# A split-precision decoder trunk: the dense layer's last halves by token tile, its last two chunks swapped, the next layer's first projection chunk by token tile

## What was changed

- The dense layer's chunks end with gate 5, up 5, down 4, down 5.
- Down 4's first half runs for both tiles. Then unit 5 is transposed, and down 4's second half and both halves of down 5 run for tile 0, then for tile 1. Tile 0's new transposes (of layer 1's norm) are issued ahead of tile 1's last half.
- The split parts of unit 5 and the high part of the last weight half have buffers of their own.
- Layer 1's first projection chunk runs whole for tile 0, then tile 1's transposes, then whole for tile 1. Its two low parts have buffers of their own. VectorE makes them before and after the addition of tile 0 to x.
- 14 idle-filling transposes at the start of layer 1 are gone.
- The wait of ScalarE on slot 3 stands inside the rounding of that chunk.

```diff
+DENSE_CHUNKS[-3:-1] = [DENSE_CHUNKS[-2], DENSE_CHUNKS[-3]]
...
 # ScalarE, layer 1
                 if L > 0:
                     projection_rounded(1)
-                    residual_squares(2 * L)
-                for t in range(NT):
+                for t in range(NT):
+                    if L > 0:
+                        residual_squares(2 * L, (t,))
                     for h in range(2):
                         bank_read(act_e, (L, "norm1", t, h))
...
 # VectorE
-                normed_turned(L, "norm1", 0)
-                tokens_remainder(0, 0)
-                normed_turned(L, "norm1", 1)
-                tokens_remainder(1, 0)
+                if L == 0:
+                    ...
+                else:
+                    weights_remainder(0)
+                    add_dense(0)
+                    weights_remainder(1)
+                    residual_scaled(2 * L, 0)
+                    normed_turned(L, "norm1", 0)
+                    tokens_remainder(0, 0)
+                    add_dense(1)
+                    tokens_remainder(0, 1)
+                    residual_scaled(2 * L, 1)
+                    normed_turned(L, "norm1", 1)
+                    tokens_remainder(1, 0)
+                    tokens_remainder(1, 1)
...
+                        if swapped and q == 2 * len(chunks) - 3:
+                            hidden(len(widths) - 1, q - 2)
...
 # TensorE
+            def project_first_by_tile(L):
+                rows = KD // 2
+                for t in range(NT):
+                    if t > 0:
+                        turned_norm(L, (t,))
+                    ...
+                    for half in range(2):
+                        pe.wait_ge(in_hi_ready, L * IN_HALVES + half + 1)
+                        pe.wait_ge(n_lo_ready, 4 * L + 2 * t + half + 1)
+                        ... 8 products with the high weights
+                        pe.wait_ge(in_lo_ready, L * IN_HALVES + half + 1)
+                        ... 4 products with the low weights
...
             def mixers(L):
-                if L > 0:
-                    keep_busy(14, 0)
-                turned_norm(L)
+                if L == 0:
+                    turned_norm(L)
+                else:
+                    project_first_by_tile(L)
...
-                    if T > 1 and m == len(chunks) - 1:
+                    if T > 1 and m == len(chunks) - 2:
+                        products(2 * m, kind, u, 0)
+                        turn_hidden(u + 1)
                         for t in tiles:
-                            for half in range(2):
-                                products(2 * m + half, kind, u, half, (t,))
-                        continue
+                            products(2 * m + 1, kind, u, 1, (t,))
+                            pe.wait_ge(a_lo_ready, n0 + (u + 2) * T)
+                            products(2 * m + 2, kind, u + 1, 0, (t,))
+                            if t == tiles[-1]:
+                                before_last_tile()
+                            products(2 * m + 3, kind, u + 1, 1, (t,))
+                        break
```

More of the change, by code:

```diff
@@ L240, in trunk, with rounded_half @@
         h_lo = m_lo
+        last_w = DENSE_GROUPS[-1][1]
+        a_hi_last, a_lo_last = (nc.alloc_sbuf_tensor_at(name, [P, NT, last_w], F32R, offset=xT_at + 4 * (KD * SEQ + n * NT * last_w))
+                                for n, name in enumerate(("a_hi_last", "a_lo_last")))
+        w_hi_last = rounded("w_hi_last", [P, last_w * D // (2 * P)], TMP0)
+        def rounded_half(q, last):
+            return w_hi_last if last else w_hi[q % SPLIT_BUFS]
+        in_lo_first = [nc.alloc_sbuf_tensor_at("in_lo_first0", [P, SLOT // 2], F32R, offset=xT_at),
+                       rounded("in_lo_first1", [P, SLOT // 2], PROJ0 + 2 * SLOT)]
         g_hi = [[rounded(f"g_hi{t}{h}", [P, KD // 2, P], PROJ0 + t * IN_COLS + c0) for h, c0 in ((0, SBQ), (1, NQ))]
@@ L762, in projection_rounded @@
                         projection_half_used(act_e, L, j - 2)
+                    if L > 0 and j == 0:
+                        act_e.wait_ge(lo_ready, 2 * DENSE_IN_SLOT_3 + 2)
                     src, w = projection_half(L, j)
@@ L777, in mixer_inputs_0 @@
                     read_out(key, xT[:, 0:4, P * t:P * t + P], ps[:, bank(key), :].rearrange("p (j q) -> p j q", j=4))
-                if L > 0:
-                    act_e.wait_ge(lo_ready, 2 * DENSE_IN_SLOT_3 + 2)
                 projection_rounded(0)
@@ L952, in turned @@
                         w = widths[u]
-                        nc.scalar.copy(a_hi[:, t if T > 1 else u % 2, 0:w], ps[:, turn_bank(t), 0:w]).then_inc(a_hi_ready, 1)
+                        to = a_hi_last if T > 1 and u == len(widths) - 1 else a_hi
+                        nc.scalar.copy(to[:, t if T > 1 else u % 2, 0:w], ps[:, turn_bank(t), 0:w]).then_inc(a_hi_ready, 1)
                 for m, (kind, u) in enumerate(chunks):
@@ L975, in ffn_rounded_parts @@
                             turned(len(widths) - 1)
-                        nc.scalar.copy(w_hi[q % SPLIT_BUFS][:, 0:w], src[:, w * half:w * half + w]).then_inc(hi_ready, 1)
+                        to = rounded_half(q, T > 1 and q == 2 * len(chunks) - 1)
+                        nc.scalar.copy(to[:, 0:w], src[:, w * half:w * half + w]).then_inc(hi_ready, 1)
                         for step in extra.get(q, ()):
@@ L1194, in latent_heads, with add_dense @@
                 V.tensor_tensor(x2, r[:, 2], r[:, 3], ALU.add).then_inc(mla_ready, 1)
+            def add_dense(t):
+                dve.wait_ge(dense_done, 1)
+                if t == NT - 1:
+                    dve.wait_ge(half_done, DENSE_HALVES)
+                for h in range(2):
+                    v = x[:, t, 512 * h:512 * h + 512]
+                    ins = V.tensor_tensor(v, v, ps[:, 4 + 2 * t + h, :], ALU.add)
+                ins.then_inc(x_dense, 1)
             def mixers(L):
-                for t in range(NT):
-                    residual_scaled(2 * L, t)
                 if L == 0:
+                    for t in range(NT):
+                        residual_scaled(2 * L, t)
                     setup_gains()
@@ L1204, in tokens_remainder, with weights_remainder @@
                     V.tensor_tensor(n_lo[v], hT[v], n_hi[v].bitcast(F32), ALU.subtract).then_inc(n_lo_ready, 1)
-                normed_turned(L, "norm1", 0)
-                tokens_remainder(0, 0)
-                normed_turned(L, "norm1", 1)
-                tokens_remainder(1, 0)
+                def weights_remainder(j):
+                    src, w = projection_half(L, j)
+                    dve.wait_ge(in_hi_ready, L * IN_HALVES + j + 1)
+                    to = in_lo_first[j] if L > 0 and j < 2 else in_lo[j % 2]
+                    V.tensor_tensor(to[:, 0:w], src, in_hi[j % 2][:, 0:w].bitcast(F32), ALU.subtract).then_inc(in_lo_ready, 1)
+                if L == 0:
[8 more added lines that the diff above has]
+                    residual_scaled(2 * L, 0)
+                    normed_turned(L, "norm1", 0)
+                    tokens_remainder(0, 0)
+                    add_dense(1)
+                    tokens_remainder(0, 1)
+                    residual_scaled(2 * L, 1)
+                    normed_turned(L, "norm1", 1)
+                    tokens_remainder(1, 0)
+                    tokens_remainder(1, 1)
                 for j in range(IN_HALVES):
@@ L1214, in mixers @@
                         turned_mixer_inputs(L, 0)
[L1215 to L1219, removed]
+                    if L == 0 or j > 1:
+                        weights_remainder(j)
+                    if (L, j) == (0, 0):
                         tokens_remainder(0, 1)
@@ L1467, in turned @@
                         dve.wait_ge(a_hi_ready, n + 1)
-                        V.tensor_tensor(a_lo[:, b, 0:w], ps[:, turn_bank(t), 0:w], a_hi[:, b, 0:w].bitcast(F32),
+                        last = T > 1 and u == len(widths) - 1
+                        hi, lo = (a_hi_last, a_lo_last) if last else (a_hi, a_lo)
+                        V.tensor_tensor(lo[:, b, 0:w], ps[:, turn_bank(t), 0:w], hi[:, b, 0:w].bitcast(F32),
                                         ALU.subtract).then_inc(a_lo_ready, 1)
+                swapped = chunks[-2][0] == "down"
                 def hidden(u, q):
@@ L1492, in ffn_remainders @@
                         before_kind, before_u = chunks[used // 2] if used >= 0 else (None, None)
-                        if before_kind == "up" and used % 2 == 1:
+                        if before_kind == "up" and used % 2 == 1 and not (swapped and before_u == len(widths) - 1):
                             hidden(before_u, used)
+                        if swapped and q == 2 * len(chunks) - 3:
+                            hidden(len(widths) - 1, q - 2)
                         if before_kind == "gate" and used % 2 == 0 and before_u > 0:
@@ L1499, in ffn_remainders @@
                         dve.wait_ge(hi_ready, q0 + (q + 1))
```

(62 more changed lines are left out.)

## What the kernel has to compute

```
for layer in range(2):
    h = rmsnorm(x, mix_norm[layer])
    proj = h @ w_in[layer]                  # 1024 -> 5560 columns
    ... three token mixers, gates, output projection ...
    x = x + merged @ w_out[layer]
    h = rmsnorm(x, ffn_norm[layer])
    if layer == 0: x = x + (silu(h @ w_gate) * (h @ w_up)) @ w_down
    else:          x = x + moe_swiglu(h, ...)
```

## Where the time went without the edit

| quantity | value |
|---|---|
| median of 3 runs (range) | 1716.35 us (1716.24 to 1717.5) |
| the profiled execution's span | 1715.0 us |
| TensorE busy | 1666.8 us, 97% of the span |
| VectorE busy | 1284.4 us, 75% |
| ScalarE busy | 1011.1 us, 59% |
| GpSimd busy | 164.7 us, 10% |
| chain that ended last, TensorE's share | 85% |
| layer 1's projection chunks, 2 MB each, issue to landing | 7.4 us (median of 19) |

### Its profile

How to read it: one execution, slowest core, us unless ns; L and a number is a source line. 1 busy time by engine, 2 the same in 40 slices (tenths; PEclk the granted TensorE clock), 3 DMA queues, 4 the chain that set the end, 5 groups by cost and what they waited for, 6 DMA issues and landing times.

```text
span 1715.0 us, 19206 instructions
## 1 busy us (share of the span) xinstructions
PE 1666.8 (97%) x7860; PEld 1321.9 (77%) x7860; DVE 1284.4 (75%) x1138; ACT 1011.1 (59%) x929; POOL 164.7 (10%) x184
## 2 busy tenths in 40 slices
PE   9998999999999899999999999999999999999998
PEld 7766757888787566678888888888888888888886
DVE  5666556444556664678998988988989989989887
ACT  4434444433434444357777777777777777777774
POOL 1127300000001570000000000000000000000002
PEclk9999999999999999989999999999999999999999
DMA  9443246453454414779999999999999999999992
GB/s 311 164 147 131 71 187 249 164 183 121 147 190 159 154 52 146 274 274 377 359 381 380 369 381 377 356 389 377 364 385 377 366 384 360 379 381 368 377 374 95
DMA packets 205781, 475.11 MB, mean 277 GB/s; under 512 B 7131, under 2 KB 21057, under 8 KB 205688
## 3 DMA queue, kind: packets, MB, share of 16 engines
q1 hardware_dynamic: 201908, 462.76, 74.1%
q0 software_dynamic: 2624, 9.44, 1.5%
q10 hardware_dynamic: 1156, 1.61, 0.3%
HBM read 468.01 MB, written 5.79 MB: 276 GB/s over the span
## 4 chain that ended last, share of the span: by engine, by line
PE 85%; DVE 9%; ACT 2%; issue 2%; DMA 1%; POOL 1%; DVEq 0%; ACTq 0%
PE ps L2150 60%; PE ps L1807 5%; PE ps L2081 3%; PE ps L1814 3%; DVE w_lo L1500 2%; PE ps L1760 2%; PE ps L2179 2%; PE ps L1775 1%; PE ps L1777 1%; PE ps L1776 1%; ACT w_hi L976 1%; PE ps L1914 1%; PE ps L1858 1%; PE ps L2101 1%; PE ps L1947 1%
## 5 line engine op out<-in xcount | busy, mean ns | idle before, releaser
L1500 DVE TENSOR_TENSOR w_lo<-arena,w_hi 128x2048 fp32r<-128x2048 f32 (+1 forms) x366 | 828.8, 2274 | 178.0 <-ACT w_hi L976 177.1
L976 ACT CAST w_hi<-arena 128x2048 fp32r<-128x2048 f32 (+1 forms) x366 | 694.1, 1897 | 225.0 <-PE ps L2150 224.9
L2150 PE MATMUL ps<-w_hi,e_hi 128*128 128x512 f32 x896 | 356.7, 398 | 0.0
L2150 PE MATMUL ps<-w_hi,e_lo 128*128 128x512 f32 x896 | 350.9, 392 | 0.0
L2150 PE MATMUL ps<-w_lo,e_hi 128*128 128x512 f32 x896 | 241.4, 391 | 0.0
L2150 PEld LDWEIGHTS ps<-w_lo,e_hi 128*128 128x128 f32 x896 | 168.3, 188 | 37.1
L2150 PEld LDWEIGHTS ps<-w_hi,e_lo 128*128 128x128 f32 x896 | 168.5, 188 | 35.3
L2150 PEld LDWEIGHTS ps<-w_hi,e_hi 128*128 128x128 f32 x896 | 168.4, 188 | 35.0
L2150 PE MATMUL ps<-w_hi,a_hi 128*128 128x512 f32 x532 | 167.9, 397 | 3.0 <-DVE a_lo L1468 3.0
L2150 PE MATMUL ps<-w_hi,a_lo 128*128 128x512 f32 x532 | 165.5, 392 | 0.0
L2150 PE MATMUL ps<-w_lo,a_hi 128*128 128x512 f32 x532 | 142.2, 391 | 0.0
(11 more groups left out here) (353 smaller groups left out, 1955.7 us busy)
## 6 DMA issues: line engine op xcount, KB each, us to landing
arena<-in_moe_w_gate_dram SPq DMA_DIRECT2D x56, 2048.0 KB, 10.5
arena<-in_moe_w_up_dram SPq DMA_DIRECT2D x56, 2048.0 KB, 10.4
arena<-in_moe_w_down_dram SPq DMA_DIRECT2D x56, 2048.0 KB, 9.8
arena<-in_w_in_dram SPq DMA_DIRECT2D x19, 2048.0 KB, 7.4
arena<-in_dense_w_gate_dram SPq DMA_DIRECT2D x5, 2048.0 KB, 7.7
arena<-in_dense_w_up_dram SPq DMA_DIRECT2D x5, 2048.0 KB, 7.7
arena<-in_dense_w_down_dram SPq DMA_DIRECT2D x5, 2048.0 KB, 7.7
arena<-in_nsa_cmp_w_dram SPq DMA_DIRECT2D x4, 2048.0 KB, 8.4
```

The costliest lines, as they stand in the source:

```text
L976: nc.scalar.copy(w_hi[q % SPLIT_BUFS][:, 0:w], src[:, w * half:w * half + w]).then_inc(hi_ready, 1)
L1500: V.tensor_tensor(w_lo[q % SPLIT_BUFS][:, 0:w], src[:, w * half:w * half + w], w_hi[q % SPLIT_BUFS][:, 0:w].bitcast(F32), ALU.subtract).th ...
L2150: ins = mm(out_, lhs, rhs, start=(opening and k == 0 and n == 0), stop=(closing and k == rows - 1 and n == len(which) - 1))
```

## Measured

Run time stayed within half a per cent, down by 0.25%.

| | before | after |
|---|---|---|
| median | 1716.3 us (10 runs, 1714.1 to 1720.0) | 1712.0 us (10 runs, 1710.2 to 1713.7) |
| ratio of times | | 0.9975, 95% interval 0.9967 to 0.9982 |
| span of the profiled execution | 1715.0 us | 1711.7 us |

The kernel is 4.3 us faster, 3.1 to 5.7 us by the interval. The predicted 1711.3 us is 0.7 us off.

A forecast was written before the change was run, and what follows sets the result against it. TensorE was taken to bound the kernel and starve where the layers meet; 2.9 us of idle time, 1.7 us of clock and some tenths made 5.0 us, giving 1711.3 us, range 1708.5 to 1714.0 us.

The forecast's parts named there:

- 7.8 us as lost before the change: Where the layers meet: idle TensorE time of about 4.6 and 1.49 us, plus 1.7 us by the lowered clock.
- three waits of about 1.1, 0.4 and 1.7 us: TensorE idle before tile 0's transposes, before the projection's tile 0, and around tile 1's transposes; about 3.2 us left.
- 5.0 us: Total gain where the layers meet: 2.9 us of idle time, 1.7 us of clock and some tenths.
- some tenths: Small part of the 5.0 us gain, from the halves following each other more closely; no exact size given.
- delay tile 0's norm by about 0.8 us: VectorE remainders of 2.28 us before tile 0's addition and before its scaling delay its norm chain by about 0.8 us.
- the clock would stay full: Where the layers meet, the granted clock stays full because no wait exceeds 2 us; worth 1.7 us.
- the gain reaches the end: The projection afterwards stays bound by TensorE, so the 5.0 us carry through to a whole time of 1711.3 us.
- the clock at half through three waits: Without fillers, three waits within 12 us cost 24 products 5.5 us: 1716.8 us; no own chance, within 0.2% got 0.19.

The follow-up runs named there:

- The dense part alone: The changed kernel with layer 1's first projection chunk put back to halves of both tiles; seam 43.07 us against 43.80 before, ratio 0.9999.
- the projection by tile alone: The changed kernel with the dense layer's chunk order and tail of before, fillers still out; seam 46.51 us against 43.80 before, ratio 1.0030.

## Afterwards

### Why the prediction held, and which of its steps did not

The main cause is that TensorE's waits where the two layers meet are now filled with the other tile's products, and that the waits which stay are short. The swapped chunks put 24 products over the multiplication of the dense layer's last unit. Tile 0 then has 24 products of the last dense chunks ahead of tile 1's, and 24 products of the projection ahead of tile 1's, so that each tile's norm runs under the other tile's products. Idle time and fillers together fall from 5.80 to 3.16 us, the granted clock there stays at its upper level (1.00, where it was 0.87 over 12.9 us), and the stretch from the last SiLU of the dense layer to the second chunk of the projection is 4.76 us shorter, 39.04 us against 43.80 us. The whole kernel gained 4.3 us (ratio 0.9975, 0.9967 to 0.9982). Point by point:

- The forecast took 7.8 us as lost before the change: 1.49 us ahead of the dense layer's last chunk, 4.6 us between the last product of the dense layer and the first of the projection, 1.7 us by the clock. Of the 6.1 us of idle time it expected three waits of about 1.1, 0.4 and 1.7 us to be left. The trace after has 0.92, 0.43 and 1.82 us, 3.17 us, and the 1.49 us are gone whole. The 6.1 us were a little too many, since the two sets of eight transposes were counted as 1.0 us each and took 1.09 and 1.17 us. By the rows it was 5.80 us, fillers included.
- It gave 5.0 us, and the stretch is 4.76 us shorter: about 2.6 us of idle time and fillers, not 2.9, about 1.6 us of clock (eight products took 0.43 us each, not 0.23), and 0.5 us that it had called "some tenths" for the closer order of the halves. Their source was another one. The four transposes of the dense layer's last unit took 0.84 us besides the wait behind them (454.16 to 455.92, less 0.92), because the second pair waits for its tile, and now take 0.35 us (447.92 to 448.27).
- It said that a remainder of VectorE would delay tile 0's norm by about 0.8 us. Moving that one instruction behind the norm made the stretch 0.79 us shorter and took the wait of 0.92 us away. The size was right. Of the way, it said that one remainder would stand before the addition of tile 0 and another before its scaling, and that VectorE would be the engine that is held. In fact the first one ended at 454.11 us, when tile 0's last product had just ended too (454.04), and delayed nothing that shows. The second held GpSimd: its one small step took 0.98 us, not 0.19, and VectorE's scaling waited for it.
- It said that the clock would stay full since no wait is over 2 us. It stayed full, at 1.00 in all windows from 453.6 to 481 us. The reason is too simple, and there was some luck in it. With the projection's chunk put back to halves TensorE waits 4.42 us and the clock is 0.65 in 9 us. With only two halves by tile it waits 3.66 us and the clock is 0.81. With the dense tail of before it waits 2.74 us and the clock is 0.70. These agree. But with only the fillers taken out of the kernel before, the clock fell to its lower level after waits of 0.58 and 0.92 us, which the kernel before has too, without a fall. And 115 us later a wait of 2.10 us was followed by no fall at all in one trace and by falls of different length in six. So waits under 2 us did not always keep the clock up, and one over 2 us did not always bring it down.
- It said that the gain reaches the end. By the medians it does within their noise: 4.3 us (3.1 to 5.7) of 4.76 us. In the two profiled executions only 3.3 us do (1715.0 to 1711.7 us). 115 us later both kernels wait 2.10 us, and the clock falls behind it. The stretch that follows took 12.1 us before and 14.1 us after, which leaves 2.7 us; the other 0.6 us come back later, at a place that was not sought. In the seven kernels traced with this wait as it was, the stretch took 12.1 us in four (two with the old dense order and no fillers between the layers, the kernel before itself, and the change with the remainder moved), 14.1 or 14.2 in two and 10.9 in one. I read the 2.0 us as scatter of the clock and not as a price of the change. One trace of each kernel can't prove it, but three things agree. The kernels with the longest and the shortest stretch, 3.3 us apart, both have the swapped chunks. In one trace of the eight the clock fell to 0.83 between 140 and 160 us, in code that no edit touches, and that kernel came to the meeting of the layers 1.55 us late. And the ten executions of the changed kernel had mean granted clocks from 0.993, with 1713.7 us, to 0.997, with 1710.3 us; the profiled one was one of the slow ones (1713.4 us, 0.993).
- Its rival was the clock at half through three waits, with 1716.8 us. It didn't come to pass, but a kernel with part of the change missing takes about that time: the kernels with the projection by halves (a wait of 4.42 us) and with two halves by tile (3.66 us) took the time of before (ratio 0.9999 for both, 0.9990 to 1.0008), by longer waits and the clock together.

The change is not a sum of its parts. The dense part alone shortens the stretch by 0.73 us, the projection by tile alone lengthens it by 2.71 us, and together they take 4.76 us away. Each covers what the other lays bare, and both alone stand without the fillers, in a wait behind which the clock fell. Within the dense part, the third half by tile is worth 3.68 us of the stretch (42.72 against 39.04), and the swap about as much (46.51 against 42.72, both with two halves by tile, though tile 0's transposes also stand later in the kernel without it). How much of the projection by tile's loss is due to the missing fillers was not tried in that kernel, and neither was the whole change with the fillers left in. In the kernel before, their removal cost half a microsecond by the trace and 0 to 3 us by the times.

### What to carry to other kernels

Where two stages meet and a norm stands between them, give one tile a lead on both sides of it. Count the lead in products against the length of the norm chain, and price a lead that is too short twice, once as idle time and once as clock: one 12 products shorter cost 2.3 us of idle time and 1.4 us by the clock here. Look in the rows of GpSimd for a small step that takes several times its usual length, and for a long VectorE instruction beside it: moving that instruction was worth 0.8 us of the stretch here, after the change, though the whole times (ratio 0.9964 with it moved, 0.9950 to 0.9978) are too few to tell it. Judge a gain of a few microseconds by the stretch that it acts in, since the clock elsewhere moved a stretch of single executions by up to 3.3 us.

### What the runs showed of the hardware

- GpSimd's 128x1 step waits for VectorE's remainder, an operation with two inputs in SBUF, when the remainder has started first. In the change the step began at 456.63 us, in the middle of the remainder (455.28 to 457.57), and ended at 457.61. With the remainder moved (464.33 to 466.61) the same step of tile 1 began at 465.08 and ended at 466.66. Alone it takes 0.19 us. The Trainium skill, page "SBUF — State Buffer", section "Who interferes with whom", states that a VectorE instruction with two SBUF inputs contends with a GpSimd instruction that reads SBUF, that the shared port pair is an exclusive lock, and that the order of issue decides which of the two blocks; the trace agrees.
- The granted clock falls at different moments in the same work. After the same wait of 2.10 us, seven traces without fillers there, each of another kernel, have stretches of 10.9 (clock 1.00 in the first 5 us), four times 12.1, 14.1 (0.50) and 14.2 us. In the one trace with fillers in that wait the fall came later and was not gone. The Trainium skill, page "TensorE: Matmul & The Clock Gate", section "What's actually happening", states that the same kernel shows a different number of slow matmuls at its start from run to run, since the judging of activity is not tied to the kernel's start. The traces agree in kind, for falls in the middle of a kernel.
- At the lower level a 512-column product took 0.43 us and at the upper 0.23 us, and eight 128-column transposes 1.85 to 1.97 us against 1.03 to 1.09 us.
